# Small loads behind the first projection units, conditioning summed as columns, and half of eight units on TensorE

### What is the reference?

```python
for layer in range(2):                       # x (1, 256, 1024) f32
    ada = silu(c) @ ada_w[layer] + ada_b[layer]          # 1024 -> 6144
    sh1, sc1, gt1, sh2, sc2, gt2 = split(ada, 6)
    h = rmsnorm(x, norm_mix_w[layer]) * (1 + sc1) + sh1
    x = x + gt1 * token_mixer(h, w_in[layer], ...)       # delta rule and window attention
    h = rmsnorm(x, norm_ffn_w[layer]) * (1 + sc2) + sh2
    f = swiglu(h, ...) if layer == 0 else moe_swiglu(h, router_w, router_b, ...)
    x = x + gt2 * f
return rmsnorm(x, final_norm_w)
```

### Which lines change?

Five things change. The small loads are issued behind projection unit 2 and, those of layer 1 and of the router, behind dense unit 2. The first projection unit is loaded ahead of the last two of the eight conditioning units. `ada_piece` makes the columns directly, with `ada_acc` as stationary weights and one column of ones as the moving side, so that the copy and the turn go. Of the first eight units TensorE multiplies two of the four row blocks itself (`fed_rows`), with the unit as weights and silu(c) as the moving column, and the ring also waits for it. The first product behind each of three modulations (`rising_blocks`) goes through both column halves for each input block as it comes, instead of all of one half and then of the other.

```diff
     UW = 2048
     units = []
 
-    NQ, NQA = 12, 4
+    NQ, NQA, FED = 12, 4, 2
     for q in range(NQA):
+        if q == NQA - 1:
+            units.append((("qkvz", 0, 0), True))
         for kh in range(2):
             units.append((("ada", 0, q, kh), False))
     ada0 = [("ada", 0, q, kh) for q in range(NQA, NQ) for kh in range(2)]
...
@@ -66,7 +68,7 @@
             units.append((ada0.pop(0), False))
 
     def mixer_units(l):
-        for j in range(6):
+        for j in range(0 if l else 1, 6):
             units.append((("qkvz", l, j), True))
         for kh in range(2):
...
@@ -501,6 +501,9 @@
                 key = units[u][0]
                 if u >= RING:
                     sp.wait_ge(taken, u - RING + 1)
+                    old = units[u - RING][0]
+                    if old[0] == "ada" and old[1] == 0 and old[2] < NQA:
+                        sp.wait_ge(fed, 2 * old[2] + old[3] + 1)
                 if key[0] == "wb":
                     dst = ring[:, u % RING, :].rearrange("p (k n) -> p k n", k=4)
                     for g in range(G):
...
@@ -518,24 +521,26 @@
                 load(u)
                 if u == 2:
                     sp.dma_start(xs[:], x[0].rearrange("(b p) d -> p b d", p=P)).then_inc(x_in, 16)
-            for tb in range(TB):
-                sp.dma_start(pos_i[:, tb:tb + 1],
-                             positions[0, tb * P:(tb + 1) * P].unsqueeze(1)).then_inc(setup_b, 16)
-            sp.dma_start(head_rows[:, 0:L * H],
-                         a_log.rearrange("l h -> (l h)").partition_broadcast(P)).then_inc(setup_b, 16)
-            sp.dma_start(head_rows[:, L * H:2 * L * H],
-                         dt_bias.rearrange("l h -> (l h)").partition_broadcast(P)).then_inc(setup_b, 16)
-            sp.dma_start(sink_rows[:].rearrange("p l h -> p (l h)"),
-                         sinks.rearrange("l h -> (l h)").partition_broadcast(P)).then_inc(setup_b, 16)
-            sp.dma_start(w_ba[:, 0],
-                         k_rows(w_in[0, :, C_BA:C_BA + 8])).then_inc(setup_b, 16)
-            sp.dma_start(w_ba[:, 1],
-                         k_rows(w_in[1, :, C_BA:C_BA + 8])).then_inc(setup_b, 16)
-            sp.dma_start(w_router[:],
-                         k_rows(router_w[0])).then_inc(setup_b, 16)
-            sp.dma_start(rb_row[:], router_b[0].partition_broadcast(P)).then_inc(setup_b, 16)
             for u in range(RING, U0):
                 load(u)
+                if units[u][0] == ("qkvz", 0, 2):
+                    for tb in range(TB):
+                        sp.dma_start(pos_i[:, tb:tb + 1],
+                                     positions[0, tb * P:(tb + 1) * P].unsqueeze(1)).then_inc(setup_b, 16)
+                    sp.dma_start(w_ba[:, 0],
+                                 k_rows(w_in[0, :, C_BA:C_BA + 8])).then_inc(setup_b, 16)
+                    sp.dma_start(head_rows[:, 0:L * H],
+                                 a_log.rearrange("l h -> (l h)").partition_broadcast(P)).then_inc(setup_b, 16)
+                    sp.dma_start(head_rows[:, L * H:2 * L * H],
+                                 dt_bias.rearrange("l h -> (l h)").partition_broadcast(P)).then_inc(setup_b, 16)
+                    sp.dma_start(sink_rows[:].rearrange("p l h -> p (l h)"),
+                                 sinks.rearrange("l h -> (l h)").partition_broadcast(P)).then_inc(setup_b, 16)
+                if units[u][0] == ("fg", 2):
+                    sp.dma_start(w_ba[:, 1],
+                                 k_rows(w_in[1, :, C_BA:C_BA + 8])).then_inc(setup_c, 16)
+                    sp.dma_start(w_router[:],
+                                 k_rows(router_w[0])).then_inc(setup_c, 16)
+                    sp.dma_start(rb_row[:], router_b[0].partition_broadcast(P)).then_inc(setup_c, 16)
 
 
             def expert_loads(item, e):
...
                 act.wait_ge(split_used, s_of[key] + 1)
 
-            def ada_copy(n, bank):
-
-                act.wait_ge(ada_sum, n)
-                act.copy(ada_rows[0:NQ, :], ps[bank][0:NQ, :]).then_inc(ada_row, 1)
-
...
@@ -978,19 +971,27 @@
                 return (w_hi[b][:].rearrange("p (k n) -> p k n", k=k),
                         w_lo[b][:].rearrange("p (k n) -> p k n", k=k))
 
-            def ada_piece(l, q, bank, first, last):
+            def ada_piece(l, q, bank, begun=False):
 
                 pe.wait_ge(taken, u_of[("ada", l, q, 1)] + 1)
-                pe.matmul(ps[bank][0:NQ, :], pick[:, NQ - 1 - q:2 * NQ - 1 - q], ada_acc[:, (NQ * l + q) % 2, :],
-                          start=first, stop=last).then_inc(ada_sum if last else ada_used, 1)
-
-            def ada_turn(n, bank):
-
-                pe.wait_ge(ada_row, n)
-                for t in range(4):
-                    ins = pe.transpose(ps[bank][:, NQ * t:NQ * (t + 1)], ada_rows[0:NQ, t * P:(t + 1) * P],
-                                       ident[0:NQ, 0:NQ])
+                for c in range(4):
+                    ins = pe.matmul(ps[bank][:, 4 * q + c:4 * q + c + 1],
+                                    ada_acc[:, (NQ * l + q) % 2, c * P:(c + 1) * P], ones[:, 0:1],
+                                    start=not begun, stop=True, skip_group_check=begun)
                 ins.then_inc(ada_ps, 1)
+
+            def fed_rows(q, kh):
+
+                u = u_of[("ada", 0, q, kh)]
+                pe.wait_ge(landed[u % RING], landed_at[u])
+                w = ring[:, u % RING, :].rearrange("p (k n) -> p k n", k=4)
+                for kk in range(4 - FED, 4):
+                    for c in range(4):
+                        ins = pe.matmul(ps[0][:, 4 * q + c:4 * q + c + 1], w[:, kk, c * P:(c + 1) * P],
+                                        c_silu[:, 4 * kh + kk:4 * kh + kk + 1],
+                                        start=q == 0 and kh == 0 and kk == 4 - FED and c == 0, stop=False,
+                                        skip_group_check=True)
+                ins.then_inc(fed, 1)
 
             def tokens(tb):
                 return slice(tb * P, (tb + 1) * P)
@@ -1020,6 +1021,20 @@
                 for t in range(2):
                     one_block(key, bank, t, m)
 
+            def rising_blocks(key, bank, m):
+
+                wh, wl = parts(key, KO)
+                for ko in range(KO):
+                    if ko % 2 == 0:
+                        pe.wait_ge(h_s, 4 * m + ko // 2 + 1)
+                    for t in range(2):
+                        o = ps[bank][:, t * T:(t + 1) * T]
+                        a, b = wh[:, ko, t * P:(t + 1) * P], wl[:, ko, t * P:(t + 1) * P]
+                        pe.matmul(o, a, hT_hi[:, ko, :], start=ko == 0 and t == 0, stop=False, skip_group_check=True)
+                        pe.matmul(o, a, hT_lo[:, ko, :], start=False, stop=False, skip_group_check=True)
+                        ins = pe.matmul(o, b, hT_hi[:, ko, :], start=False, stop=ko == KO - 1, skip_group_check=True)
+                ins.then_inc(split_used, 1)
+
             def gate_row(n, dg, banks):
 
                 pe.wait_ge(gtd_s, n)
...
@@ -1037,13 +1052,18 @@
             for l in range(L):
                 if l == 0:
                     pe.wait_ge(cols_s, 1)
+                    pe.wait_ge(csil, 1)
                     for q in range(NQA):
-                        ada_piece(0, q, 0, q == 0, q == NQA - 1)
-                    ada_turn(1, 0)
-
-                turn_x(2 * l, m_xn)
+                        for kh in range(2):
+                            fed_rows(q, kh)
+                        if q == 2:
+                            turn_x(0, m_xn)
+                        ada_piece(0, q, 0, True)
+                else:
+                    turn_x(2 * l, m_xn)
                 def narrow(w, bank):
 
+                    pe.wait_ge(setup_c if l else setup_b, SETUP_C if l else SETUP_B)
                     for ko in range(KO):
                         ins = pe.matmul(ps[bank][0:2 * H, 0:T], w[:, ko, :], m_tmp[:, ko, :],
...
@@ -1058,7 +1078,10 @@
                 for j in range(6):
                     if j >= 2:
                         pe.wait_ge(raw_s, 6 * l + j - 1)
-                    two_blocks(("qkvz", l, j), j % 2, None if j else 2 * l)
+                    if j:
+                        two_blocks(("qkvz", l, j), j % 2)
+                    else:
+                        rising_blocks(("qkvz", l, 0), 0, 2 * l)
                     if j == 0:
                         narrow(w_ba[:, l], 2)
...
@@ -1294,11 +1317,9 @@
                         ins = pe.matmul(o, v_new[rows, h, :], AT[rows, tb * H + h, rows], start=n == 0, stop=True)
                     ins.then_inc(o_ps, 1)
                     if l == 0 and n in (0, 2):
-                        ada_piece(0, 9 + n // 2, 1, False, False)
+                        ada_piece(0, 9 + n // 2, 1)
                 if l == 0:
-                    ada_piece(0, 11, 1, False, True)
-                if l == 0:
-                    ada_turn(2, 1)
+                    ada_piece(0, 11, 1)
 
                 pe.wait_ge(osq_s, l + 1)
```

(66 more changed lines are left out.)

### What does the profiler show before the change?

How to read it: one execution, slowest core, us unless ns; L and a number is a source line. 1 busy time by engine, 2 the same in 40 slices (tenths; PEclk the granted TensorE clock), 3 DMA queues, 4 the chain that set the end, 5 groups by cost and what they waited for, 6 DMA issues and landing times.

```text
span 1942.4 us, 25749 instructions
## 1 busy us (share of the span) xinstructions
PE 1794.1 (92%) x9708; PEld 1494.5 (77%) x9708; DVE 1513.9 (78%) x1475; ACT 1085.4 (56%) x917; POOL 88.6 (5%) x139
## 2 busy tenths in 40 slices
PE   3988998899998989998799999999999999999996
PEld 1877877788887878876587787877878778788785
DVE  6768937977756667446788898898988989888888
ACT  2563215433333472232677777777777777877774
POOL 4010000000000010001000000000000010000100
PEclk9999989999999999898899999999999999999999
DMA  9525744788873414224699999999999999999994
GB/s 302 179 87 183 230 129 152 245 297 301 279 243 109 152 44 109 85 71 148 245 375 352 387 355 370 364 359 378 355 373 372 357 372 365 360 378 364 352 370 174
DMA packets 261719, 520.78 MB, mean 268 GB/s; under 512 B 12202, under 2 KB 75924, under 8 KB 261652
## 3 DMA queue, kind: packets, MB, share of 16 engines
q1 hardware_dynamic: 257988, 506.21, 73.7%
q0 software_dynamic: 3664, 13.63, 1.8%
HBM read 511.42 MB, written 8.39 MB: 268 GB/s over the span
## 4 chain that ended last, share of the span: by engine, by line
PE 76%; DVE 13%; ACT 6%; issue 3%; SPq 1%; DMA 0%; DVEq 0%; ACTq 0%
PE bank L964 17%; PE bank L965 17%; PE bank L966 17%; PE bank L970 6%; PE bank L971 5%; PE bank L972 5%; DVE w_lo L1508 2%; DVE ada_acc L1529 2%; DVE w_lo L2042 2%; ACT w_hi L933 2%; PE bank L1456 1%; PE bank L984 1%; ACT w_hi L691 1%; PE bank L1229 1%; PE bank L1203 1%
## 5 line engine op out<-in xcount | busy, mean ns | idle before, releaser
L2042 DVE TENSOR_TENSOR w_lo<-ring,w_hi 128x2048 fp32r<-128x2048 f32 x336 | 768.3, 2291 | 118.2 <-ACT w_hi L933 114.8
L933 ACT CAST w_hi<-ring 128x2048 fp32r<-128x2048 f32 x336 | 640.0, 1910 | 131.7 <-PE bank L966 131.6
L964 PE MATMUL bank<-w_hi,xg_hi 128*128 128x512 f32 x896 | 358.6, 400 | 23.1 <-DVE w_lo L2042 23.1
L966 PE MATMUL bank<-w_hi,xg_lo 128*128 128x512 f32 x896 | 353.8, 395 | 0.0
L965 PE MATMUL bank<-w_lo,xg_hi 128*128 128x512 f32 x896 | 353.8, 395 | 0.0
L970 PE MATMUL bank<-hT_hi,w_hi 128*128 128x256 f32 x960 | 282.3, 294 | 12.9 <-DVE w_lo L1508 6.3
L1508 DVE TENSOR_TENSOR w_lo<-ring,w_hi 128x2048 fp32r<-128x2048 f32 x96 | 219.5, 2290 | 87.5 <-ACT w_hi L691 87.3
L971 PE MATMUL bank<-hT_lo,w_hi 128*128 128x256 f32 x960 | 274.7, 286 | 0.0
L972 PE MATMUL bank<-hT_hi,w_lo 128*128 128x256 f32 x960 | 274.4, 286 | 0.0
L691 ACT CAST w_hi<-ring 128x2048 fp32r<-128x2048 f32 x96 | 182.3, 1901 | 81.7 <-PE bank L966 45.5
L964 PEld LDWEIGHTS bank<-w_hi,xg_hi 128*128 128x128 f32 x896 | 168.8, 188 | 67.6 <-issue 21.2
(11 more groups left out here) (393 smaller groups left out, 2071.4 us busy)
## 6 DMA issues: line engine op xcount, KB each, us to landing
ring<-in_moe_w_gate_dram SPq DMA_DIRECT2D x112, 1024.0 KB, 7.1
ring<-in_moe_w_up_dram SPq DMA_DIRECT2D x112, 1024.0 KB, 7.4
ring<-in_moe_w_down_dram SPq DMA_DIRECT2D x112, 1024.0 KB, 7.4
ring<-in_ada_w_dram SPq DMA_DIRECT2D x48, 1024.0 KB, 5.6
ring<-in_w_in_dram SPq DMA_DIRECT2D x38, 1024.0 KB, 5.1
ring<-in_ffn_w_gate_dram SPq DMA_DIRECT2D x14, 1024.0 KB, 6.3
ring<-in_ffn_w_up_dram SPq DMA_DIRECT2D x14, 1024.0 KB, 5.1
ring<-in_ffn_w_down_dram SPq DMA_DIRECT2D x14, 1024.0 KB, 5.4
```

The lines of the kernel that those rows point to most:

```text
L933: act.copy(w_hi[p % NS_MOE][:], ring[:, p % RING, :]).then_inc(hi_ready, 1)
L964: pe.matmul(o, xh, wh, start=start, stop=False)
L966: return pe.matmul(o, xl, wh, start=False, stop=stop)
L2042: dve.tensor_tensor(w_lo[p % NS_MOE][:], ring[:, p % RING, :], f32(w_hi[p % NS_MOE][:]), ALU.subtract).then_inc(taken, 1)
```

### What were the times without the change?

| | |
|---|---|
| measured, median of 3 | 1943.98 us (1943.7 to 1944.88) |
| profiled execution: its own time, its span | 1944.16 us, 1942.4 us |
| busy, TensorE / VectorE / ScalarE | 92% / 78% / 56% of the span |
| chain that ended last: TensorE / VectorE / ScalarE | 76% / 13% / 6% |
| first VectorE operation on a conditioning unit | 9.56 us |
| moved by DMA in 10 to 20, 20 to 30, 30 to 40 us | 392, 220, 371 GB/s |
| matmul of `ada_piece`, duration min / median / max | 592 / 599 / 1061 ns, x48 |

### What did the forecast say?

The prediction took the start as bound by loads and later layers by TensorE. Its terms, 6.3 + 8 + 3 + 2 - 3.5, gave about 16 us saved and a time of 1928 us, range 1919 to 1938.

### Faster or slower?

About level: a run takes 0.23% less time than it did.

The changed kernel takes 1938.83 us (median of 20, 1935.62 to 1942.64) against 1943.87 us (median of 20): ratio 0.9977, 95% interval 0.9969 to 0.9985. It is faster by 5 us where 16 were forecast, and the time lies outside the range of 1919 to 1938. The profiled execution has a span of 1934.0 us, 8.4 less than before, and is one of the shortest: the twenty times lie mostly in two groups, near 1935.8 and near 1941.3 us.

A forecast was written before the change was run, and what follows sets the result against it.

The forecast's parts named there:

- a forecast of 36.5: Start: the first input's modulation begins near 36.5 us instead of 42.8, through less work behind the last landing, 6.3 us saved.
- reordered first products: First products at the start, in layer 1 and the first dense unit: up to 24 matmuls of 0.12 us each, 8 us saved.
- The loss of 3.5 us forecast for the small loads: Small loads land near 43 us, when the narrow product wants them; later ones interrupt the dense stage's stream: 3 to 4 us lost.
- the price of a pass: Start, behind the last landing: sixteen unit passes and eight of the piece on TensorE, 0.13 us each, 3.1 us in all.
- The way to a slower kernel that the prediction named: Start: passes cost 0.265 us, 160 and the turns hold TensorE until 56 us, other savings 9 us; 1949 us, chance slower 0.06.
- The loads: Start: about 10.5 MB at 392 GB/s from 5.6 us still ends near 32.4 us, so the landing saves nothing.
- the worth of the small ones: Start: with the small loads gone from there, the loads run on without a gap; one projection unit precedes the last conditioning unit.
- the missing 2.7: First layer's reordered first product: up to 24 matmuls of 0.12 us saved, 2.7 us.
- The turns and the pieces: Turns gone from the other two stages, 3 us counted of 5.4 held; shorter late pieces, about 2 us over twenty.
- The two terms: Removed turns in the other two stages, 3 us; late pieces of eight short passes replacing two of 0.6 us, about 2 us.

### Why was the prediction wrong?

**The main cause.** TensorE's own work on the first eight conditioning units (1 MB of weights each) bound the start and took back what the other parts could give. Of each unit TensorE multiplied two of four row blocks, as 16 passes of 128x128 fp32 weights with one moving column; with the column pieces (8 passes for every two units, which sum VectorE's part over the partitions) that makes 160 passes, one behind another, each 0.2135 us at the lower level of the clock: 34 us, and 3.5 us for the turns of x (its 16 turning passes) in the same queue. So the modulation of the first input began at 44.1 us in one profiled execution and at 47.2 us in another, against 42.8 us before and a forecast of 36.5. With one row block instead of two for TensorE it began at 39.4 us and the kernel took 1932.3 us, 10.8 us below the kernel before timed beside it, where the change was 5.0 below; with none, 41.2 us and 1933.1 us, 9.9 below. The 5 us that the change did gain come from forming the columns directly: alone, that took 7.7 us off.

By these medians that second row block cost 5.8 of the 11 us that are missing from the forecast gain of 16. In the profiled execution the start missed its forecast by 7.6 us (1.3 later, where 6.3 earlier was forecast) and the reordered first products missed theirs by 6.8 (1.2 found, where 8 were forecast). Two things went the other way. The loss of 3.5 us forecast for the small loads did not appear, and some 3 us of the profiled gain of 8.4 (1.5 in the first mixer, most of 2.1 in layer 1) come from stretches at the lower clock that fell otherwise in the two traces. The prediction has no term for those: that part is luck. A second set of ten times of the same kernel showed only 1.6 us of gain (ratio 0.9987, 0.9974 to 1.0).

**The failed step: the price of a pass.** The prediction took an estimated 0.13 us from the turning of 12-row weights (four of those turns take 0.60 us in its row, 0.15 each) and applied it only to the 24 passes behind the last landing, 3.1 us in all. With 128 rows and columns of fp32 weights a pass took 0.2135 us at the lower level and 0.11 us at the upper one. It also never set the sum of all passes against the 26 us over which the units land (9.1 to 34.7 us): TensorE needed 6.83 us for a pair of units and 1.71 us for their piece, 8.5 us, where a pair lands in some 5.4 (an estimate, 2.1 MB at the 387 GB/s that were moved from 15 to 25 us). The way to a slower kernel that the prediction named, 160 passes and the turns in a row, had the right mechanism: 9.2 + 160 x 0.2135 + 3.5 gives 46.9 us, and the second trace shows 47.2. Its time of 1949 us was too long, as it took 0.265 us a pass. That figure is 1.06 us for four turns of x with the end of the last one in it; in the kernel before the turns start 0.213 us apart.

**Why the passes were slow.** The clock of TensorE stayed at its lower level while it ran one-column passes back to back from 9.2 to 33 us; it rose at 36.8 us, just behind the 16 turns with 128 columns each, and fell again at 40.2 us while one-column passes ran. The turns alone do not settle it: in the other execution they ran at the same time, 33.2 to 36.7 us, and the clock first rose at 54.7 us, within the first product. Why the two executions differ is open. With the same weights and 128 moving columns the clock rose at 15.2 us, TensorE then waited for loads, and the kernel took 1932.2 us with the modulation at 38.7 us. The Trainium skill, page "TensorE: Matmul & The Clock Gate", section "What's actually happening", says that the throttled clock is the default and that activity releases it; the start of the traces here, slow until a first step (passes 0.213 us apart until 36.8 us in the changed kernel), agrees. The table in that section of the Trainium skill puts the upper clock beside the state that it names busy; here an engine busy for 24 us stayed low, and the measurement decides.

**The loads: landing wrong by 2.3 us, the worth of the small ones right in direction.** The last early unit was forecast to land at 32.4 us as before, since a projection unit stands ahead of it where the small loads stood; it landed at 34.7. The forecast reckoned with 392 GB/s throughout, and 369 were moved from 25 to 35 us; what the rest of the 2.3 us is, no run shows. With the small loads put back in the one-row-block version it landed at 38.9, and that kernel took 3.2 us more. So they are worth 4 us at the start, which the change could not use: VectorE waited 7.4 us for TensorE.

**The reordered first products: 8 us forecast, 1.2 found.** In the first layer the span from modulation to the narrow product (the one right behind the first product) was 10.2 us before and 10.3 after. The product ran at the lower clock, 0.21 us a matmul instead of 0.12, until 50.4 us: some 17 matmuls, an estimated 1.6 us, which is part of the missing 2.7. In the dense stage the first product did end 1.9 us earlier, 0.9 of it because the stage began earlier, but the next one waits for VectorE's split of its weights (`w_lo`), which comes behind the modulation and one more conditioning unit. The chain of waits before and then after shows the same 2.2 us split ahead of it (start us, us, what):

```profile
356.66 2.21 DVE w_lo L1508
358.87 0.04 issue
358.92 0.38 PE bank L970
```

```profile
355.74 2.21 DVE w_lo L1531
357.95 0.04 issue
357.99 0.39 PE bank L963
```

The distance between the two kernels is the 0.9 us of before that stage. The trace of before already has TensorE idle for 1.2 us ahead of that line, so an earlier end of the first product could give nothing there. Only in layer 1 did 1.2 us arrive; it is missing in the kernel that forms the columns directly and keeps the old order of products.

**The turns and the pieces: right in size.** Forecast at 5 us, found at 4.1 us in the dense stage (0.24 us a piece from the product before it to the product behind it, 1.05 against 1.29 us, and the turn) and some 0.8 us in the rest of the first mixer. The two terms are not right one by one: at the forecast's own 0.13 us a pass twenty pieces would give 3.2 us and not 2. With the columns formed directly, and the loads, the row blocks and the products as before, the kernel took 1935.4 us against 1943.1, of which its trace gives 1.5 us to a low stretch that it lacks. So this part alone carries the measured gain.

**The losses of 3.5 us from later small loads: not found.** The narrow product, the first to need one of the small loads, came directly behind the first product, and the dense stage lost nothing at the three loads within it: its gain is 4.1 us with them and, in the version with all small loads early, without them.

**Why the median says 5 and the trace 8.4 us.** Whether the clock rises behind the turns of x decides how long the fourth pair of units takes: 4.32 us in the one trace and 6.83 in the other. Traced executions with and without that rise have spans of 1934.0 and 1938.2 us, and the twenty times lie at both ends. That this one step explains the spread of all the times is argued from two traces, and what decides it was not tried.

### What carries over to other kernels?

Before work is given to an idle engine, add up all of it against the stream that feeds it, in the queue order with what else stands there, and price it at the clock that the engine has in that stage: read it from durations, since the view of the granted clock shows 1.00 before the first recorded step. Here a pass of a matrix with one vector cost the same as one with 128 moving columns, 0.213 us at the lower clock and 0.112 at the upper, so a narrow moving side saved nothing. Try several shares: of 0, 1 and 2 parts in 4 the earliest start here was with 1 (39.4 us against 41.2 and 44.1), while the times with 0 and 1, 1933.1 and 1932.3 us, are too close to part. Of a product that is made to end sooner, ask first what the next one waits for.

### What did the runs show of the hardware that was not expected?

- A pass of 128x128 fp32 weights with one moving column took 0.2135 us at the lower level and about 0.11 us at the upper; with 128 moving columns the passes start 0.213 and 0.112 us apart at the two levels (sixteen at the upper, with the end of the last, take 2.05 us). The columns cost nothing that shows beside the weights.
- TensorE ran one-column passes back to back for 24 us with the clock low; with 128 columns in each the clock rose at 15.2 us. More work in the same instructions made the start 5.4 us shorter.
- The first projection ran in the same low stretch: here the busy phase that ended with the clock down also slowed what followed it, until 50.4 us.
